# A hybrid decoder step on one Trainium2 core: one sweep of the value table, early one-hot rows, reordered tail norms

## Chip, core and metric

The kernel is written directly for the engines of one core of one Trainium2 chip, with hand-placed semaphores and hand-placed SBUF addresses. The metric is the device time of one execution in microseconds (us).

## What is computed

One layer of a decoder for 256 prompt tokens and 64 decode tokens (8 sequences of 8), model width 2048: an input projection, dilated attention beside a short convolution, an output projection and a layer norm; then a channel mixer that retrieves experts (PEER), a second norm, and a gated per-layer embedding (PLE). The change touches what comes after the first norm, and the norm itself.

```python
def layer_norm(x, g, b):
    xf = x.astype(jnp.float32)
    mu = jnp.mean(xf, -1, keepdims=True)
    var = jnp.mean(jnp.square(xf - mu), -1, keepdims=True)
    return ((xf - mu) * lax.rsqrt(var + LN_EPS) * g + b).astype(x.dtype)
...
    def block(args):
        xt, et, gt = args
        u = u_tab[et]
        h = jnp.einsum('nd,nkd->nk', xt, u, preferred_element_type=jnp.float32)
        a = (gt * jax.nn.gelu(h, approximate=False)).astype(v_tab.dtype)
        return jnp.einsum('nk,nkd->nd', a, v_tab[et])
...
    h = layer_norm(DEEPNORM_ALPHA * h + mixed, ln1_g, ln1_b)
    h = layer_norm(DEEPNORM_ALPHA * h + peer_ffn(h, peer_wq, peer_subkeys, peer_u, peer_v), ln2_g, ln2_b)
    gate = jax.nn.sigmoid(jnp.einsum('btd,de->bte', h, ple_gate))
    return h + gate * jnp.einsum('btp,pd->btd', p_i, ple_proj)
```

There are 16384 experts (128 first keys by 128 second keys); each token uses 128 of them (8 heads of 16). All values are float32.

## The kernel before

Tokens stand in three tiles: tile 0 is the 64 decode tokens, tiles 1 and 2 are 128 prompt tokens each. Each engine has its own program; the order of work is the order in which these programs are written out, and semaphores join them. Products keep float32 precision by splitting each operand into a rounded part ("hi") and a remainder ("lo") and adding three matmuls (split_mm, L1285 to L1287).

After the first norm, the mixer works as follows.

*Prompt dots.* GpSimd gathers one expert row of the first table per token (L501, an indirect DMA of 128 rows of 8 KB) into a ring of seven slots, and VectorE multiplies and sums it with the tokens (prompt_dot, L1133): 256 steps. Into these, VectorE's selection of experts is mixed.

*Builds.* For the value table the prompt tokens are handled densely: a gate matrix of 256 tokens by 16384 experts is built in SBUF (gm, 128 KB per partition), in 64 groups of four tokens: 32 for each prompt tile. For a token, TensorE multiplies a matrix of one-hot rows of the second key (tile one_hot_second, esta) with gated one-hot rows of the first key (tile one_hot_first_gated, emov), both with two buffers (build, L1529). VectorE makes the gated rows (L1149). ScalarE makes the second ones (Abs at L678, then Relu at L683) and copies the result from PSUM into gm (L687); in groups 33, 35, ... VectorE makes the second rows (L1153) and the copy (L1158). The first 32 groups run beside the prompt dots of tile 2, the other 32 after them.

*Dense product.* The gate matrix times the value table, 256 pieces. A piece is 128 rows of the value table by half of its columns (512 KB, tile v_raw, ring of five), loaded by SyncE. The first 128 pieces sweep the table with the left half of the columns and the last 128 sweep it again with the right half, with four PSUM banks as accumulators; between them the sums of the first half are copied out (y0). For each piece ScalarE rounds a strip of the gate matrix (L724, tile gate_matrix_hi) and the piece itself (L728, v_hi, three buffers); VectorE forms the strip's remainder (L1213, gate_matrix_lo); the piece's remainder v_lo is formed by GpSimd for even pieces (L518) and by VectorE for odd ones (L1216); TensorE does 12 matmuls.

*Decode rows.* Beside the dense product the decode tokens' experts are done one row at a time, two rows per token side by side on 128 partitions: 64 gathers of the first table (L509) with a dot each (decode_op, L1194), then a gelu, then 64 gathers of the value table with a scaled sum (L1202). The decode tokens, and later their sums, stand in the other four PSUM banks (ydec). A table DECODE_AT says after which piece each step comes: a dot after every second piece, a sum after every 1.75 pieces from piece 134 on. GpSimd issues the gather of step i + 3 behind step i.

*Tail.* VectorE adds the sums to the residual (add_experts), normalizes the prompt tiles, folds the decode sums and normalizes tile 0 (layer_norm; its root is on ScalarE, L626, layer_norm_root). The PLE product (L1578) and its copies (L739) stand ahead of these roots in ScalarE's program. The normalized tokens are transposed (transposes, L1277) and split (L548, L783); 16 pieces of the gate weight are rounded (L535), their remainders formed by GpSimd (L487), and multiplied; a sigmoid and the final sum follow.

## Time and profile before

| | us |
|---|---|
| median of three runs | 2939.64 |
| the three runs | 2926.61, 2939.64, 2969.9 |
| the profiled execution | 2922.91 |
| its span in the profile | 2921.1 |

The profile is of a single execution. The span runs from the first to the last recorded instruction. Engines are named PE (TensorE; PEld is its weight load), DVE (VectorE), ACT (ScalarE), POOL (GpSimd) and SP (SyncE). A matmul's recorded time overlaps the next one's, so the pace of matmuls is read from the busy time of a stretch divided by their number. "L1213" is line 1213 of the kernel before. An idle time stands in brackets with what ended it.

### The profile page before, as it was taken

Reading aid. Unit: us, or ns where it says so; the run is one execution under the profiler, and the core shown is the slowest. Engines: PE = TensorE matmul, PEld = TensorE weight load, DVE = VectorE, ACT = ScalarE, POOL = GpSimd, SP = SyncE. Lnnn points to the kernel's source line nnn. Section 1 sums busy time; section 2 is a strip of 40 time slices with the busy share of each in tenths; the row PEclk is TensorE's granted clock in tenths of the full one; section 3 lists DMA queues with packets and bytes.
Section 4 is the critical chain, followed back from the end, with each engine's and each line's share of the span. In section 5 each row is a group of like instructions: output and inputs, shape, how many; then the busy total and the mean of one; then the engine's idle time right before and its main releaser. Section 6 shows DMA issues by size and latency. Waiting matters only on the chain.

```text
span 2921.1 us, 30024 instructions
## 1 busy us (share of the span) xinstructions
PE 1997.2 (68%) x11494; PEld 1589.5 (54%) x11494; DVE 1878.7 (64%) x2674; ACT 929.2 (32%) x1305; POOL 1421.9 (49%) x612
## 2 busy tenths in 40 slices
PE   7999988999896960000002222699999888888588
PEld 6889965555585960000001111577777666666277
DVE  1007341222014268999999999988989899896512
ACT  2222233344222220000002222655555445454222
POOL 4556620000253536766866767155555455454144
PEclk9999996787897985555555555999999999999799
DMA  9887878999978688999998989199999799897344
GB/s 332 301 301 291 326 238 237 254 246 276 297 263 320 244 297 354 400 365 389 418 389 310 366 341 401 59 354 345 359 353 351 282 329 337 321 340 240 122 150 173
DMA packets 162122, 881.72 MB, mean 302 GB/s; under 512 B 18562, under 2 KB 20162, under 8 KB 104292
## 3 DMA queue, kind: packets, MB, share of 16 engines
q1 hardware_dynamic: 106724, 477.70, 47.6%
q0 software_dynamic: 55296, 402.68, 35.4%
q8 instruction: 62, 1.02, 0.1%
q14 instruction: 40, 0.33, 0.0%
HBM read 871.28 MB, written 141.63 MB: 347 GB/s over the span
## 4 chain that ended last, share of the span: by engine, by line
issue 35%; DVE 26%; PE 15%; POOL 13%; DMA 8%; ACT 1%; POOLq 0%; DVEq 0%; ACTq 0%
DVE expert_rows L1133 14%; DMA v_raw<-in_peer_v 7%; POOL w_lo L487 7%; PE psum L1285 5%; PE psum L1287 5%; PE psum L1286 5%; POOL expert_rows L501 3%; POOL v_lo L518 3%; DVE psum L1202 2%; DVE one_hot_first_gated L1149 2%; DVE gate_matrix_lo L1213 1%; ACT v_hi L728 1%; DMA expert_rows<-in_peer_u,experts 1%; DVE v_lo L1216 1%; POOL expert_rows L509 0%
## 5 line engine op out<-in xcount | busy, mean ns | idle before, releaser
L487 POOL TENSOR_TENSOR w_lo<-w_raw,w_hi 128x2048 fp32r<-128x2048 f32 x80 | 373.6, 4671 | 683.8 <-ACT w_hi L535 683.8
L501 POOL DMA_INDIRECT expert_rows<-in_peer_u,experts x256 | 522.4, 2041 | 230.7 <-DVE expert_rows L1133 115.8
L1133 DVE SCALAR_TENSOR_TENSOR expert_rows<-expert_rows,x_tokens 128x2048 f32<-128x2048 f32 x256 | 572.5, 2286 | 13.7 <-DMA expert_rows<-in_peer_u,experts 13.3
L1285 PE MATMUL psum<-v_hi,gate_matrix_hi 128*128 128x512 f32 x1024 | 415.4, 406 | 76.2 <-POOL v_lo L518 68.0
L518 POOL TENSOR_TENSOR v_lo<-v_raw,v_hi 128x1024 fp32r<-128x1024 f32 x128 | 312.2, 2439 | 255.9 <-ACT v_hi L728 255.0
L1286 PE MATMUL psum<-v_lo,gate_matrix_hi 128*128 128x512 f32 x1024 | 409.7, 400 | 0.0
L1287 PE MATMUL psum<-v_hi,gate_matrix_lo 128*128 128x512 f32 x1024 | 409.3, 400 | 0.0
L1213 DVE TENSOR_TENSOR gate_matrix_lo<-gate_matrix,gate_matrix_hi 128x256 fp32r<-128x256 f32 x256 | 271.8, 1066 | 63.5 <-ACT gate_matrix_hi L724 62.4
L728 ACT ACTIVATE v_hi<-v_raw 128x1024 fp32r<-128x1024 f32 x256 | 269.5, 1053 | 117.1 <-DMA v_raw<-in_peer_v 116.6
L535 ACT ACTIVATE w_hi<-w_raw 128x2048 fp32r<-128x2048 f32 x80 | 153.2, 1917 | 437.9 <-PE psum L1287 403.6
L1285 PEld LDWEIGHTS psum<-v_hi,gate_matrix_hi 128*128 128x128 f32 x1024 | 195.3, 191 | 146.7 <-issue 101.5
L1529 PE MATMUL psum<-one_hot_first_gated,one_hot_second 128*128 128x128 f32 x512 | 104.4, 368 | 236.0 <-DVE one_hot_first_gated L1149 221.2
L724 ACT ACTIVATE gate_matrix_hi<-gate_matrix 128x256 fp32r<-128x256 f32 x256 | 173.2, 677 | 273.2 <-PE psum L1287 270.6
L1529 PEld LDWEIGHTS psum<-one_hot_first_gated,one_hot_second 128*128 128x128 f32 x512 | 89.5, 263 | 251.0 <-DVE one_hot_first_gated L1149 244.4
L1287 PEld LDWEIGHTS psum<-v_hi,gate_matrix_lo 128*128 128x128 f32 x1024 | 195.3, 191 | 48.2
L1286 PEld LDWEIGHTS psum<-v_lo,gate_matrix_hi 128*128 128x128 f32 x1024 | 195.8, 191 | 44.8
L1285 PE MATMUL psum<-act_T_hi,w_hi 128*128 128x320 f32 x640 | 199.1, 311 | 3.8 <-POOL w_lo L487 2.4
L1216 DVE TENSOR_TENSOR v_lo<-v_raw,v_hi 128x1024 fp32r<-128x1024 f32 x128 | 185.2, 1447 | 23.6 <-ACT v_hi L728 22.9
L1287 PE MATMUL psum<-act_T_hi,w_lo 128*128 128x320 f32 x640 | 197.8, 309 | 0.0
L1286 PE MATMUL psum<-act_T_lo,w_hi 128*128 128x320 f32 x640 | 197.8, 309 | 0.0
L1285 PE MATMUL psum<-w_hi,act_T_hi 128*128 128x512 f32 x480 | 188.7, 393 | 5.9 <-POOL w_lo L487 4.4
L1510 PE MATMUL psum<-identity,expert_part 128*128 128x128 f32 x2 | 0.7, 449 | 278.4 <-DVE row_max L1100 278.4
(289 smaller groups left out, 3557.3 us busy)
## 6 DMA issues: line engine op xcount, KB each, us to landing
v_raw<-in_peer_v SPq DMA_DIRECT2D x256, 512.0 KB
out<-in_state_attn_k SPq DMA_DIRECT2D x64, 1020.0 KB, 7.4
out<-in_state_attn_v SPq DMA_DIRECT2D x64, 1020.0 KB, 17.6
w_raw<-in_w_in SPq DMA_DIRECT2D x48, 1024.0 KB, 5.3
keys_old<-in_state_attn_k SPq DMA_DIRECT2D x16, 1536.0 KB, 17.7
values_old<-in_state_attn_v SPq DMA_DIRECT2D x8, 3072.0 KB, 17.3
keys_last<-in_state_attn_k SPq DMA_DIRECT2D x8, 2048.0 KB, 13.8
values_last<-in_state_attn_v SPq DMA_DIRECT2D x8, 2048.0 KB, 20.4
```

What stands on the lines that cost most here:

```text
L487: nc.gpsimd.tensor_tensor(l_, r_, h_.bitcast(f32), ALU.subtract).then_inc(w_lo_ready, 1)
L501: pool.indirect_dma_start(ring[n % NSLOT][:, :], None, u_tab, bass.IndirectOffsetOnAxis(idx_p[:, n // PAIRS, n % PAIRS:n % PAIRS + 1], 0)) ...
L518: nc.gpsimd.tensor_tensor(vlo[m % RL][:, :], vrl[m % RL][:, :], vhi[m % HS][:, :].bitcast(f32), ALU.subtract).then_inc(vl_p, 1)
L724: A(ghs[:, m % ST, :], gm[:, :, m % NK], ACT.Copy).then_inc(ah_ok, 1)
L728: A(vhi[m % HS][:, :], vrl[m % RL][:, :], ACT.Copy).then_inc(vh_ok, 1)
L1133: V.scalar_tensor_tensor(out=g, in0=g, scalar=1.0, in1=xt[:, t, :], op0=ALU.mult, op1=ALU.mult, accum_out=hdot[:, t, j:j + 1]).then_inc(u_ ...
L1213: V.tensor_tensor(gls[:, m % ST, :], gm[:, :, m % NK], ghs[:, m % ST, :].bitcast(f32), ALU.subtract).then_inc(al_ok, 1)
L1216: V.tensor_tensor(vlo[m % RL][:, :], vrl[m % RL][:, :], vhi[m % HS][:, :].bitcast(f32), ALU.subtract).then_inc(vl_d, 1)
L1285: MM(out, lh, rh, start=start, stop=False)
L1286: MM(out, lh, rl, start=False, stop=False)
L1287: return MM(out, ll, rh, start=False, stop=stop)
L1529: m = MM(PS[:, g % 4, j * NK:(j + 1) * NK], esta[:, g % 2, j, :], emov[:, g % 2, j, :], start=True, stop=True)
```

## The change

1. The dense product sweeps the value table once. Piece m is now block m // 2 with column half m % 2, and all eight PSUM banks accumulate: four for each half. The strip of the gate matrix is rounded and subtracted once per block, ahead of its even piece. The copies between the halves go. The rings move: v_raw has four slots at 136 KB and one at 176 KB, in the place of the gated one-hot rows.
2. The decode tokens stay in SBUF (ydec is now tile x_tokens, first part) instead of PSUM. For the sums they are scaled in place by the residual's factor, and the fold and the addition of the second half come at the end of the dense loop. Steps of the sums come after every 27/16 pieces.
3. The second one-hot rows of groups 32 to 47 are made by ScalarE during groups 24 to 31, two groups at a time, in the place in gm that the group's result will take. Of groups 48 to 63 VectorE does every fourth.
4. A layer norm's last three passes become two.
5. In the tail the roots of the prompt norms stand ahead of the PLE copies on ScalarE, and the decode norm stands between the transposes of the two prompt tiles.

```diff
-        ydec = PS[:, 4:8, :].rearrange("p a c -> p (a c)")
-
-        by_dve = lambda g: g >= GROUPS // 2 and g % 2 == 1
+        ydec = xt[:, 0, :]
+
+        early = lambda g: GROUPS // 2 <= g < GROUPS * 3 // 4
+        by_dve = lambda g: g >= GROUPS * 3 // 4 and g % 4 == 3
+
+        def second_one_hot(g, j):
+            return gm[:, EG * g + j, :] if early(g) else esta[:, g % 2, j, :]
...
-        W_AT = {134 + (7 * i) // 4: 64 + i for i in range(64)}
+        W_AT = {134 + (27 * i) // 16: 64 + i for i in range(64)}
...
             for m in range(PIECES):
+                if m == 0:
+                    sp.wait_ge(u_free, 128)
                 if m == 2:
-                    sp.wait_ge(u_free, 128)
+                    sp.wait_ge(u_free, 256)
                 if m == 4:
-                    sp.wait_ge(u_free, 256)
+                    sp.wait_ge(ab_mm, GROUPS)
                 if m >= RL:
                     sp.wait_ge(vd_used, m - RL + 1)
-                sp.dma_start(vrl[m % RL][:, :], v_rows[:, m % NK, m // NK, :]).then_inc(v_raw[m % RL], 16)
-
-            sp.wait_ge(d_free, 128)
-            sp.dma_start(xt2[:, 1:3, :], yp_v).then_inc(x2_in, 16)
-            sp.dma_start(xt2[0:TS, 0, :], ys_v).then_inc(x2_in, 16)
-            sp.wait_ge(al_ok, PIECES)
+                sp.dma_start(vrl[m % RL][:, :], v_rows[:, m // 2, m % 2, :]).then_inc(v_raw[m % RL], 16)
+                if m == 250:
+                    sp.wait_ge(d_free, 128)
+                    sp.dma_start(xt2[0:TS, 0, :], ydec[TS:128, :]).then_inc(fold_in, 16)
+                    sp.dma_start(xt2[:, 1:3, :], yp_v).then_inc(x2_in, 16)
+
+            sp.wait_ge(al_ok, NK)
             sp.dma_start(plew[:, :, :], wple_v).then_inc(ple_in, 16)
+            sp.wait_ge(xd_ok, 1)
...
+                if g >= GROUPS // 4 * 3 // 2:
+                    for x in range(2):
+                        one_hots(GROUPS // 2 + 2 * (g - GROUPS // 4 * 3 // 2) + x)
...
             for m in range(PIECES):
-                if m == NK + ST - 1:
-                    act.wait_ge(vd_used, NK)
-                    A(y0[:, 0, :], PS[:, 0:2, :].rearrange("p a c -> p (a c)"), ACT.Copy).then_inc(y0_a, 1)
+                k = m // 2
                 if m == GELU_AT:
                     dots_gelu(2, 0, 64)
-                if m >= ST:
-                    act.wait_ge(vd_used, m - ST + 1)
-                A(ghs[:, m % ST, :], gm[:, :, m % NK], ACT.Copy).then_inc(ah_ok, 1)
+                if m % 2 == 0:
+                    if k >= ST:
+                        act.wait_ge(vd_used, 2 * (k - ST) + 2)
+                    A(ghs[:, k % ST, :], gm[:, :, k], ACT.Copy).then_inc(ah_ok, 1)
+                if m >= HS:
+                    act.wait_ge(vd_used, m - HS + 1)
...
+            layer_norm_root(3)
+            layer_norm_root(4)
             act.wait_ge(ple_in, 48)
...
+            for t in range(3):
+                ple_T_copy(t)
+            ple_copies(0, 12)
+            transposed_hi(2, 0, 4)
+            layer_norm_root(5)
+            transposed_hi(2, 4, 8)
             hi(80, 0, W_GATE)
             hi(81, 1, W_GATE)
-            transposed_hi(2, 0, 8)
-            layer_norm_root(5)
             transposed_hi(2, 8, 12)
...
-                link(V.tensor_scalar(x, x, mv[0:r, 0:1], std[0:r, 1:2], ALU.subtract, ALU.mult))
-                link(V.tensor_tensor(x, x, gb[0:r, 0, :], ALU.mult))
-                V.tensor_tensor(x, x, gb[0:r, 1, :], ALU.add).then_inc(ln_ok, 1)
+                link(V.scalar_tensor_tensor(out=x, in0=x, scalar=mv[0:r, 0:1], in1=gb[0:r, 0, :],
+                                            op0=ALU.subtract, op1=ALU.mult))
+                V.scalar_tensor_tensor(out=x, in0=x, scalar=std[0:r, 1:2], in1=gb[0:r, 1, :],
+                                       op0=ALU.mult, op1=ALU.add).then_inc(ln_ok, 1)
...
-                        V.memset(ydec, 0.0).then_inc(y_zero, 1)
+                        V.tensor_scalar(ydec[0:TS, :], ydec[0:TS, :], ALPHA, None, ALU.mult)
+                        V.memset(ydec[TS:128, :], 0.0).then_inc(y_zero, 1)
...
             for m in range(PIECES):
-                if m == NK + ST - 1:
-                    dve.wait_ge(vd_used, NK)
-                    V.tensor_scalar(y0[:, 1, :], PS[:, 2:4, :].rearrange("p a c -> p (a c)"), 1.0, None, ALU.mult).then_inc(y0_d, 1)
-                dve.wait_ge(ah_ok, m + 1)
-                V.tensor_tensor(gls[:, m % ST, :], gm[:, :, m % NK], ghs[:, m % ST, :].bitcast(f32), ALU.subtract).then_inc(al_ok, 1)
-                if m % 2 == 1:
+                k = m // 2
+                if m % 2 == 0:
+                    dve.wait_ge(ah_ok, k + 1)
+                    V.tensor_tensor(gls[:, k % ST, :], gm[:, :, k], ghs[:, k % ST, :].bitcast(f32), ALU.subtract).then_inc(al_ok, 1)
+                else:
...
                 if m in DECODE_AT:
                     decode_op(DECODE_AT[m])
+            dve.wait_ge(d_free, 128)
+            dve.wait_ge(fold_in, 16)
+            xd = xt2[0:TS, 0, :]
+            V.tensor_tensor(xd, xd, ydec[0:TS, :], ALU.add).then_inc(xd_ok, 1)
...
-            transposed_lo(2, 0, 8)
...
+            transposed_lo(2, 0, 4)
+            dve.wait_ge(xd_ok, 1)
             layer_norm(5, 0, ln2)
-            transposed_lo(2, 8, 12)
+            transposed_lo(2, 4, 12)
...
-                        i = split_mm(PS[:, 2 * t + c, :], (ghs[:, m % ST, tc], gls[:, m % ST, tc]),
-                                     (vhi[m % HS][:, cc], vlo[m % RL][:, cc]), m % NK == 0, m % NK == NK - 1)
+                        i = split_mm(PS[:, 4 * h + 2 * t + c, :], (ghs[:, k % ST, tc], gls[:, k % ST, tc]),
+                                     (vhi[m % HS][:, cc], vlo[m % RL][:, cc]), k == 0, k == NK - 1)
```

How this moves instructions, at the three places of which the prediction speaks. VectorE's program at the start of the dense product, before (names carry the number of a buffer):

```order
L1213 TENSOR_TENSOR gate_matrix_lo<-gate_matrix,gate_matrix_hi 128x256
L1194 SCALAR_TENSOR_TENSOR expert_rows_99,dots<-expert_rows_99,psum 128x2048
L1213 TENSOR_TENSOR gate_matrix_lo<-gate_matrix,gate_matrix_hi 128x256
L1216 TENSOR_TENSOR v_lo_116<-v_raw_111,v_hi_121 128x1024
L1213 TENSOR_TENSOR gate_matrix_lo<-gate_matrix,gate_matrix_hi 128x256
L1194 SCALAR_TENSOR_TENSOR expert_rows_100,dots<-expert_rows_100,psum 128x2048
```

The same place after the change (L1230 is what was L1213, L1211 what was L1194, L1233 what was L1216):

```order
L1230 TENSOR_TENSOR gate_matrix_lo<-gate_matrix,gate_matrix_hi 128x256
L1211 SCALAR_TENSOR_TENSOR expert_rows_97,dots<-expert_rows_97,x_tokens 128x2048
L1233 TENSOR_TENSOR v_lo_113<-v_raw_108,v_hi_118 128x1024
L1230 TENSOR_TENSOR gate_matrix_lo<-gate_matrix,gate_matrix_hi 128x256
L1211 SCALAR_TENSOR_TENSOR expert_rows_98,dots<-expert_rows_98,x_tokens 128x2048
```

One of two strip subtractions per pair of pieces is gone, and the decode dot reads x_tokens (SBUF) in the place of psum.

VectorE's program where the decode sums begin, before:

```order
L1199 MEMSET psum 128x2048
L1202 SCALAR_TENSOR_TENSOR psum<-expert_rows_100,dots,psum 128x2048
L1213 TENSOR_TENSOR gate_matrix_lo<-gate_matrix,gate_matrix_hi 128x256
L1216 TENSOR_TENSOR v_lo_115<-v_raw_110,v_hi_120 128x1024
L1202 SCALAR_TENSOR_TENSOR psum<-expert_rows_101,dots,psum 128x2048
L1213 TENSOR_TENSOR gate_matrix_lo<-gate_matrix,gate_matrix_hi 128x256 x2
L1216 TENSOR_TENSOR v_lo_117<-v_raw_112,v_hi_122 128x1024
```

After the change, the same place (L1220 is what was L1202):

```order
L1216 TENSOR_SCALAR x_tokens<-x_tokens 64x2048
L1217 MEMSET x_tokens 64x2048
L1220 SCALAR_TENSOR_TENSOR x_tokens<-expert_rows_98,dots,x_tokens 128x2048
L1233 TENSOR_TENSOR v_lo_112<-v_raw_107,v_hi_117 128x1024
L1220 SCALAR_TENSOR_TENSOR x_tokens<-expert_rows_99,dots,x_tokens 128x2048
L1230 TENSOR_TENSOR gate_matrix_lo<-gate_matrix,gate_matrix_hi 128x256
L1233 TENSOR_TENSOR v_lo_114<-v_raw_109,v_hi_119 128x1024
```

Here too every second strip subtraction is gone, a scaling of the 64 decode tokens has come ahead of the sums, and the sums read and write x_tokens.

ScalarE's program behind the last piece, before, from the last PLE copies on:

```order
L739 ACTIVATE ple_out<-psum 64x512
L739 ACTIVATE ple_out<-psum 128x512 x2
L626 ACT_TABLE_LOAD
L626 ACTIVATE ln_std<-ln_var_eps 128x1 x2
L535 ACTIVATE gate_w_hi<-gate_w_raw 128x2048 x2
L548 ACTIVATE out_T_hi<-psum 128x4x128 x8
L626 ACTIVATE ln_std<-ln_var_eps 128x1
L548 ACTIVATE out_T_hi<-psum 128x4x64 x4
```

After the change, from the last rounded piece to the first PLE copies:

```order
L738 ACTIVATE v_hi_117<-v_raw_107 128x1024
L632 ACT_TABLE_LOAD
L632 ACTIVATE ln_std<-ln_var_eps 128x1 x2
L746 ACTIVATE ple_T<-psum 128x2x64
L746 ACTIVATE ple_T<-psum 128x2x128 x2
L753 ACTIVATE ple_out<-psum 64x512
L753 ACTIVATE ple_out<-psum 128x512 x2
```

And from the last PLE copies on:

```order
L753 ACTIVATE ple_out<-psum 128x512 x2
L554 ACTIVATE out_T_hi<-psum 128x4x128 x4
L632 ACTIVATE ln_std<-ln_var_eps 128x1
L554 ACTIVATE out_T_hi<-psum 128x4x128 x4
L541 ACTIVATE gate_w_hi<-gate_w_raw 128x2048 x2
L554 ACTIVATE out_T_hi<-psum 128x4x64 x4
```

The two roots of the prompt norms (ln_std) have moved ahead of the PLE work, and the rounding of the first two gate weight pieces (gate_w_hi) behind the rounding of the prompt tokens (out_T_hi).

## Rows read from the trace of the kernel before

**Rows 1.** Stretches: length, busy us of PE, PEld, DVE, ACT, POOL; PEclk, DMA share, GB/s

```profile
1887.00:2287.00 400.00, 382.51 (x1600) 300.30 (x1601) 353.43 (x332) 221.54 (x269) 227.27 (x132) 0.99 0.93 341
2287.00:2660.00 373.00, 321.28 (x1307) 248.49 (x1306) 346.36 (x226) 179.59 (x218) 198.55 (x116) 0.97 0.90 325
2660.00:2703.00 43.00, 40.42 (x168) 32.17 (x167) 24.25 (x22) 19.46 (x24) 14.70 (x6) 0.96 0.64 200
```

**Rows 2.** One line's instructions: shortest/median/longest ns, first and last start

```profile
L1194 DVE SCALAR_TENSOR_TENSOR expert_rows<-expert_rows,psum x64: 2265/2276/2292, 1884.6 to 2259.3; 128x2048 f32<-128x2048 f32 x64
...
L1202 DVE SCALAR_TENSOR_TENSOR psum<-expert_rows,dots,psum x64: 2332/2343/2367, 2287.5 to 2664.7; 128x2048 f32<-128x2048 f32 x64
```

**Rows 3.** Chain of waits in the dot stretch: start, us, what ended last

```profile
2155.30 8.88 DMA v_raw<-in_peer_v
2164.20 1.07 ACT v_hi L728
2165.34 2.38 POOL v_lo L518
```

**Rows 4.** VectorE and GpSimd in order of time, dot stretch: start, us, engine

```profile
2109.58 0.61 DVE L1213 TENSOR_TENSOR gate_matrix_lo<-gate_matrix,gate_matrix_hi 128x256 fp32r<-128x256 f32 x1 [0.46 <-ACT gate_matrix_hi L724]
2110.11 2.28 DVE L1194 SCALAR_TENSOR_TENSOR expert_rows<-expert_rows,psum 128x2048 f32<-128x2048 f32 x1
...
2112.39 2.25 DVE L1213 TENSOR_TENSOR gate_matrix_lo<-gate_matrix,gate_matrix_hi 128x256 fp32r<-128x256 f32 x1
...
2111.85 2.40 POOL L518 TENSOR_TENSOR v_lo<-v_raw,v_hi 128x1024 fp32r<-128x1024 f32 x1 [3.38 <-ACT v_hi L728]
```

**Rows 5.** The same view in the sum stretch

```profile
2319.95 1.20 DVE L1216 TENSOR_TENSOR v_lo<-v_raw,v_hi 128x1024 fp32r<-128x1024 f32 x1
2321.08 2.75 DVE L1213 TENSOR_TENSOR gate_matrix_lo<-gate_matrix,gate_matrix_hi 128x256 fp32r<-128x256 f32 x1
2323.75 2.34 DVE L1202 SCALAR_TENSOR_TENSOR psum<-expert_rows,dots,psum 128x2048 f32<-128x2048 f32 x1
...
2320.82 2.62 POOL L518 TENSOR_TENSOR v_lo<-v_raw,v_hi 128x1024 fp32r<-128x1024 f32 x1
```

**Rows 6.** One line's instructions: the convolution, and GpSimd's issues of gathers

```profile
L853 DVE SCALAR_TENSOR_TENSOR conv_u<-conv_z,conv_weights,conv_u x16: 555/557/4959, 348.4 to 368.9; 128x336 f32<-128x336 f32 x16
...
L501 POOL DMA_INDIRECT expert_rows<-in_peer_u,experts x256: 937/1908/2938, 1098.6 to 1809.1; - x128
...
L509 POOL DMA_INDIRECT expert_rows<-in_peer_u,experts_decode_packed x64: 1007/1032/2246, 1817.6 to 2245.4; - x64
```

**Rows 7.** VectorE and ScalarE in order of time, second half of the builds

```profile
1833.64 2.13 DVE L1149 TENSOR_SCALAR one_hot_first_gated<-iota,expert_parts_T,expert_weights_T 128x128 f32<-128x128 f32 x8
...
1837.07 2.14 DVE L1149 TENSOR_SCALAR one_hot_first_gated<-iota,expert_parts_T,expert_weights_T 128x128 f32<-128x128 f32 x8
...
1832.68 1.28 ACT L678 ACTIVATE one_hot_second<-iota,expert_parts_T 128x128 f32<-128x128 f32 x4 [0.78 <-PE psum L1529]
1833.98 0.63 ACT L683 ACTIVATE one_hot_second<-one_hot_second 128x512 f32<-128x512 f32 x1
1834.52 0.58 ACT L687 ACTIVATE gate_matrix<-psum 128x512 f32<-128x512 f32 x1
```

**Rows 8.** Groups by line: passes of the layer norms, busy us, mean ns, idle before

```profile
L1000 DVE TENSOR_TENSOR x_tokens<-x_tokens,ln_gain_bias 128x2048 f32<-128x2048 f32 (+1 forms) x3 | 6.9, 2290 | 0.1
...
L999 DVE TENSOR_SCALAR x_tokens_again<-x_tokens_again,ln_mean_var,ln_std 128x2048 f32<-128x2048 f32 (+1 forms) x3 | 4.0, 1344 | 0.1
```

**Rows 9.** The tail in order of time, and the gate weights' group

```profile
2713.45 24.43 PE L1578 MATMUL psum<-ple_weights,ple_T 128*64 128x512 f32 x48 [0.47 <-ACT ple_T L734]
...
2740.07 0.16 DVE L998 RECIPROCAL ln_std<-ln_std 128x1 f32<-128x1 f32 x1 [20.79 <-ACT ln_std L626]
...
2794.74 0.80 PE L1285 MATMUL psum<-gate_w_hi,out_T_hi 128*128 128x512 f32 x1 [3.93 <-POOL gate_w_lo L487]
...
L487 POOL TENSOR_TENSOR gate_w_lo<-gate_w_raw,gate_w_hi 128x2048 fp32r<-128x2048 f32 x16 | 77.1, 4824 | 128.8 <-ACT gate_w_hi L535 128.8
```

More of the change, by code:

```diff
@@ L285, in decoder_step, with hots_act @@
         W_MAIN, W_GATE = (raw, whi, wlo), (graw, ghi, glo)
-        ydec = PS[:, 4:8, :].rearrange("p a c -> p (a c)")
-        by_dve = lambda g: g >= GROUPS // 2 and g % 2 == 1
+        ydec = xt[:, 0, :]
[3 more added lines that the diff above has]
+            return gm[:, EG * g + j, :] if early(g) else esta[:, g % 2, j, :]
+        def hots_act(g):
+            return sum(not by_dve(x) and not early(x) for x in range(g + 1))
         def builds_act(g):
@@ L728, in _, with ple_T_copy @@
                 A(vhi[m % HS][:, :], vrl[m % RL][:, :], ACT.Copy).then_inc(vh_ok, 1)
+            layer_norm_root(3)
+            layer_norm_root(4)
             act.wait_ge(ple_in, 48)
-            for t in range(3):
+            def ple_T_copy(t):
                 c0, r = TILES[t]
```

110 lines of the change are left out of this document (48 added, 62 removed).

## Prediction

> **What bounds the kernel now.** The stage the change touches most is the dense product with the value table, 256 pieces of half a table block each, so I read busy time by stretch first. [rows 1] are its two long stretches and its end: while the decode dots are formed (the dot stretch), while the decode sums are formed (the sum stretch), and the last pieces. TensorE is busy 96% of the first, 86% of the second. VectorE is at 88% and 93%, the DMA engines at 93% and 90%. Nothing is far from its limit, and the limit changes between the two stretches.
>
> The first and last decode step of each stretch give its pace [rows 2]. Dots: 63 steps in 2259.3 - 1884.6 = 374.7 us, 5.95 us each, and one step comes every two pieces. Sums: 63 steps in 2664.7 - 2287.5 = 377.2 us, 5.99 us each, one step every 1.75 pieces. TensorE's own need is 24 matmuls a pair: 382.51 us over 1600 of them [rows 1] gives 5.74 us. So the dots run within 4% of TensorE, and the sums, with 1.75 pieces to a step (5.0 us by that price), do not.
>
> What ends last in the dot stretch is in the chain of waits: load of a piece 8.88 us, its rounding 1.07, its remainder on GpSimd 2.38, then TensorE [rows 3]. The sum 12.3 us stands against the four pieces that pass between the release of a slot and its next use, 11.5 us at TensorE's price. In the sum stretch VectorE is what the others wait for, as follows.
>
> **The port that VectorE and GpSimd share.** In [rows 4] GpSimd's remainder runs from 2111.85 to 2114.25. VectorE's decode dot, which has one operand in PSUM, runs its normal 2.28 us over the beginning of it. The next VectorE instruction, a subtraction with both inputs in SBUF, takes 2.25 us where the same one took 0.61 at 2109.58. In [rows 5] the same subtraction takes 2.75 us: GpSimd, which had been waiting, got in at the end of the instruction before. So it loses 2.75 - 0.61 = 2.14 us, and that is the price of one GpSimd remainder to a VectorE whose next instruction reads two SBUF tensors.
>
> The change moves the decode operand from PSUM to SBUF (the tile x_tokens). The decode step then reads two SBUF tensors. A scalar_tensor_tensor of that form is in [rows 6]: L853, normally 0.557 us, takes 4.959 at worst, beside GpSimd's w_lo. GpSimd suffers too: the gather's issue takes 1.032 us in the decode steps (PSUM operand) and 1.908 in the prompt dots (two SBUF operands).
>
> The Trainium skill states this as a rule (SBUF — State Buffer, section "Who interferes with whom"): a VectorE instruction with two SBUF inputs and a GpSimd instruction that reads SBUF exclude each other for the whole instruction. The trace agrees (2.25 against 0.61 us). By that rule the decode step loses the cover it has now, and the sum is the -13 us below; without the rule it is Rival 1's -60.
>
> **Part 1, one sweep.** Removed: 128 of 256 roundings of the gate matrix on ScalarE and 128 subtractions on VectorE, the two copies of the first half's sums, and the stop of TensorE between the halves. TensorE's 3072 matmuls and the bytes stay.
>
> Dots. VectorE's own steps a pair, taken from start to start: subtraction 0.53 (2109.58 to 2110.11), decode dot 2.28 (2110.11 to 2112.39) [rows 4], remainder of the odd piece 1.13 (2319.95 to 2321.08) [rows 5]. They were 2 x 0.53 + 2.28 + 1.13 = 4.47, part of GpSimd's 2.40 hidden under the dot. They become 3.94, but nothing is hidden any more: plus 2.14, 6.08 us. That is above TensorE's 5.74, so VectorE together with the port sets the pace. Since four limits lie within 10% of each other, I add 2%: 6.2 us. 63 x (6.2 - 5.95) = +16 us. Bounds: TensorE's 5.74 (-13 us); and 7.3 if the port's wait falls in the load loop of [rows 3] (Rival 2).
>
> Sums. By the same prices a piece costs VectorE half of (1.13 + 2.14 + 2 x 0.53) now, and 1.75 pieces and a 2.28 step make 1.75 x 2.17 + 2.28 = 6.07; 5.99 was measured, so the prices hold there. Afterwards a piece costs half of (1.13 + 2.14 + 0.53) = 1.90, and with a step every 27/16 pieces 1.6875 x 1.90 + 2.28 = 5.49. The DMA would be at 0.90 x 5.99/5.49 = 98%, hence 5.6. 63 x (5.6 - 5.99) = -25 us. Lower bound, the DMA at 100%: a step needs 1.05 + 1.6875 x 0.524 = 1.93 MB against 1.97 MB now, 0.90 x 5.99 x 0.98 = 5.3 (-43 us). Upper 6.4, if every odd step has the chain remainder 1.20, decode step 2.34, issue 1.91, remainder 2.62 [rows 5, 6] before the next piece (+26 us).
>
> Between the stretches the copies of the sums go (-3 us), and a scaling of the decode tokens comes (about the 1.3 us of [rows 8], inside that). As the sums finish four pieces earlier in the order, four more pieces follow the last step: 4 x 2.87 = +11 us. Dense product: +16 - 25 - 3 + 11 = -1 us.
>
> **Part 2, early one-hots.** Before, two groups take 3.43 us (1833.64 to 1837.07), VectorE having no gap; 32 groups take 55 us [rows 7]. Groups 32 to 47 now need VectorE for the gated rows alone, 2.13/2 = 1.06 us, and matmuls behind them: I take 1.3. In groups 48 to 63 ScalarE makes three of four one-hots (1.28 + 0.63) and three of four copies (0.58): 3 x 2.49 = 7.5 us for four groups. 16 x 1.3 + 4 x 7.5 = 51 us, -3 us (from -8 to +5). The 16 early one-hots, 31 us of ScalarE, lie beside VectorE's last prompt dots, where ScalarE is idle most of the time; without that cover they would cost those 31 us. The first four value loads start later but still during those dots, and the fifth, now after the last build, is not needed until four pieces have run.
>
> **Part 3, norms.** Three full passes become two: 1.34 + 2.29 + 2.29 becomes 2 x 2.29 us [rows 8]. In the first norm TensorE waits for each tile: 3 x 1.34 = -4 us (0 to -5.5).
>
> **Part 4, tail.** Before, the first norm's root stands behind twelve PLE copies: VectorE waits 20.79 us [rows 9]. Now the roots come first, and both prompt norms are done some 30 us sooner. But the PLE product (24.43 us) is then late: it waits for ScalarE until the second root, about 19 us after the dense end, and ends about 45 after it. Next come transposes (about 5), the decode norm between them (about 8: statistics, root and two passes of 2.29), and only then ScalarE's rounding of the gate weights (about 2) and GpSimd's remainder (4.82 [rows 9]): the first gate piece at about 63, both pieces for prompt tiles to 74, decode transposes and tile to 82, rounding and remainder of the third piece to about 86.5 us. It started at 2794.74, 91.3 us after the dense end near 2703.4. So -5 us (from -12 to +8): the stall moves from VectorE to the PLE product.
>
> **Sum.** -1 - 3 - 4 - 5 = -13 us on the profiled 2922.91: 2910. The three runs shown have a median of 2939.64, 17 us above that execution; on it, 2927 us. About 2% (59 us) is what a measurement of this kernel can tell from no change, so I forecast no change.
>
> **Rivals.** 1: the decode step does not suffer from the port as L853 does, since the lost time falls in VectorE's waits. Then dots run at 5.74 (-13), sums at the DMA's 5.3 (-43), and with -3 + 11 - 12 the sum is -60: 2880 us. For it: GpSimd starts its remainder as soon as the rounding is done, and VectorE has idle time in the dots. Against it: 3.94 + 2.14 exceeds 5.74, so VectorE will have no idle time. 2, slower: the port's wait falls on the load loop. GpSimd waits for a decode step to end before its remainder: 8.88 + 1.07 + 2.28 + 2.38 = 14.6 us over four pieces, 7.3 a pair: 63 x 1.35 = +85. Sums at 6.4: +26. With -3 + 11 - 12: +107, 3047 us. With the sums at 6.4 it exceeds 2% from about 6.5 us a pair on. For it: that loop is already what ends last. Against it: the load's 8.88 us is mostly queueing at a 93% busy DMA, and shrinks when the pace drops. 3: no effect at all, the builds and tail giving nothing because the next wait stands right behind: 2940 us, within 2%.
>
> **Chances.** Forecast 0.64, Rival 3 0.15, Rival 1 0.11, Rival 2 0.10. Faster by over 2% 0.11, within 0.79, slower 0.10. The range goes just past Rival 1's time below; above it takes in dots at 7.1 us a pair with the sums as forecast (+72 - 25 - 3 + 11 - 12 = +43): 2875 to 2985.
>
> **What would show it.** Right: decode steps 6.1 to 6.3 us apart in the dots and 5.5 to 5.7 in the sums; some decode steps of 4 to 4.5 us instead of all at 2.28; the gather's issue near 1.9 us; TensorE below 96% in the dots; the wait for ScalarE's root gone, the PLE product later. Wrong: dots at 5.7 with decode steps all near 2.28 (Rival 1), or above 6.5 with TensorE waiting for GpSimd's remainder (Rival 2).

## The result, and the profile after

The kernel after the change takes 2972.89 us (median of 20 runs, 2956.7 to 2993.13), the kernel before it 2937.57 us (median of 20 runs beside them): 1.0137 times as long, 95% interval 1.011 to 1.0164. That is 35 us slower where 13 us less were forecast; it lies within 2%, but it is a real difference in the other direction. Ratios with an interval are estimates over the runs without a few slow ones, and can differ by up to 0.003 from the quotient of the two medians (here 1.012). The profiled execution's span is 2961.4 us against 2921.1.

Where the 40.3 us between the two spans came from, by the starts of the first and last matmul of the dense product:

| part | before | after | difference | forecast |
|---|---|---|---|---|
| until the dense product starts | 1887.6 | 1881.2 | -6.4 | -7 (builds, norms) |
| dot stretch, first to last dot | 374.7 | 411.2 | +36.5 | +16 |
| last dot to first sum step | 28.2 | 24.8 | -3.4 | -3 |
| sum stretch, first to last step | 377.2 | 384.2 | +7.0 | -25 |
| last sum step to the end of the dense product | 38.3 | 52.8 | +14.5 | +11 |
| dense product in all | 815.5 | 868.3 | +52.8 | -1 |
| from there to the end | 218.1 | 211.9 | -6.2 | -5 |

(The rows inside the dense product leave out -1.7 us: in the kernel after, the first dot starts 4.7 us ahead of the first matmul, before it was 3.0.) All of the loss is in the dense product, and it is in both of its long stretches.

The stretches of the kernel after, with the columns of [rows 1]:

```profile
1881.00:2297.00 416.00, 388.80 (x1536) 280.24 (x1536) 411.75 (x256) 170.32 (x192) 267.08 (x129) 0.99 0.91 319
2297.00:2702.00 405.00, 342.99 (x1344) 265.84 (x1344) 316.58 (x181) 149.73 (x168) 255.61 (x118) 0.93 0.85 306
```

In the dots VectorE is now busy 411.75 of 416 us, 99%, where it was 88%; TensorE fell from 96% to 93%. In the sums it is the reverse: VectorE fell from 93% to 78% (316.58 of 405), TensorE is at 85%, the DMA at 85%, and the granted clock of TensorE at 0.93 (0.97 before). There nobody is near a limit, so the time is in waits.

The decode steps and GpSimd's two kinds of work, by line, with the columns of [rows 2] (L1211 is the dot that was L1194, L1220 the sum step that was L1202, L514 the gather's issue, L523 GpSimd's remainder):

```profile
L1211 DVE SCALAR_TENSOR_TENSOR expert_rows<-expert_rows,x_tokens x64: 2269/4968/4987, 1876.5 to 2287.7; 128x2048 f32<-128x2048 f32 x64
...
L1220 DVE SCALAR_TENSOR_TENSOR x_tokens<-expert_rows,dots,x_tokens x64: 2332/2340/4993, 2312.5 to 2696.7; 128x2048 f32<-128x2048 f32 x64
...
L514 POOL DMA_INDIRECT expert_rows<-in_peer_u,experts_decode_packed x64: 1690/1692/2245, 1812.9 to 2273.3; - x64
L514 POOL DMA_INDIRECT expert_rows<-in_peer_v,experts_decode_packed x64: 939/1045/2824, 2279.8 to 2681.9; - x64
...
L523 POOL TENSOR_TENSOR v_lo<-v_raw,v_hi x128: 2355/2410/5283, 1877.0 to 2739.9; 128x1024 fp32r<-128x1024 f32 x128
```

The median dot takes 4.97 us; all were 2.28 before [rows 2]. Dots are (2287.7 - 1876.5)/63 = 6.53 us apart (5.95 before, 6.2 forecast), sum steps (2696.7 - 2312.5)/63 = 6.10 (5.99 before, 5.6 forecast). In the sums the median step is as short as ever; there GpSimd's remainder takes up to 5.28 us, and VectorE pays too: counted in the trace, 12 of the 64 steps, 26 of VectorE's 53 remainders and 20 of GpSimd's 53 are lengthened.

VectorE and GpSimd in order of time in the dot stretch, the same view as [rows 4]:

```profile
2103.66 0.61 DVE L1230 TENSOR_TENSOR gate_matrix_lo<-gate_matrix,gate_matrix_hi 128x256 fp32r<-128x256 f32 x1
2104.19 4.95 DVE L1211 SCALAR_TENSOR_TENSOR expert_rows<-expert_rows,x_tokens 128x2048 f32<-128x2048 f32 x1
...
2109.07 1.21 DVE L1233 TENSOR_TENSOR v_lo<-v_raw,v_hi 128x1024 fp32r<-128x1024 f32 x1
...
2102.87 1.69 POOL L514 DMA_INDIRECT expert_rows<-in_peer_u,experts_decode_packed  x1 [2.44 <-DVE expert_rows L1211]
2104.59 2.39 POOL L523 TENSOR_TENSOR v_lo<-v_raw,v_hi 128x1024 fp32r<-128x1024 f32 x1
```

GpSimd ends its remainder at 2106.98, the dot ends at 2109.14, 2.16 us later: nearly the whole dot lies behind the remainder. GpSimd issues the next gather when a dot ends (2102.87), then starts the remainder, and the next dot stands there at the same moment. So the two meet in nearly every pair (60 of the 64 dots are lengthened), 2.69 us lost each time (4.97 - 2.28).

The chain of waits there (start, us, what ended last) is only VectorE, over and over:

```profile
2104.27 4.88 DVE expert_rows L1211 x2
2109.14 1.14 DVE v_lo L1233
2110.28 0.53 DVE gate_matrix_lo L1230
```

4.88 + 1.14 + 0.53 = 6.55 us a pair. The load loop of [rows 3] has gone from it. TensorE does wait for GpSimd's remainder, but 0.3 us at the longest (waits of 1885 to 2290: us in total, times, longest):

```profile
PE psum L1298 <- POOL v_lo L523: 15.8, 57, 0.3
```

The sum stretch, VectorE, GpSimd, ScalarE and TensorE in order of time:

```profile
2409.82 2.33 DVE L1220 SCALAR_TENSOR_TENSOR x_tokens<-expert_rows,dots,x_tokens 128x2048 f32<-128x2048 f32 x1
2412.08 1.21 DVE L1233 TENSOR_TENSOR v_lo<-v_raw,v_hi 128x1024 fp32r<-128x1024 f32 x1
2413.21 0.58 DVE L1230 TENSOR_TENSOR gate_matrix_lo<-gate_matrix,gate_matrix_hi 128x256 fp32r<-128x256 f32 x1
2413.70 4.40 DVE L1220 SCALAR_TENSOR_TENSOR x_tokens<-expert_rows,dots,x_tokens 128x2048 f32<-128x2048 f32 x1
2422.53 1.23 DVE L1233 TENSOR_TENSOR v_lo<-v_raw,v_hi 128x1024 fp32r<-128x1024 f32 x1 [4.43 <-ACT v_hi L738]
...
2409.63 1.04 POOL L514 DMA_INDIRECT expert_rows<-in_peer_v,experts_decode_packed  x1 [3.63 <-DVE x_tokens L1220]
2410.69 5.26 POOL L523 TENSOR_TENSOR v_lo<-v_raw,v_hi 128x1024 fp32r<-128x1024 f32 x1
...
2421.44 1.06 ACT L738 ACTIVATE v_hi<-v_raw 128x1024 fp32r<-128x1024 f32 x1 [7.46 <-PE psum L1300]
...
2416.10 0.76 PE L1298 MATMUL psum<-v_hi,gate_matrix_hi 128*128 128x512 f32 x1 [4.12 <-POOL v_lo L523]
```

GpSimd's remainder had to wait for the gather's issue, and that 3.63 us for a decode step. When it starts at 2410.69, VectorE is inside a step with two SBUF inputs, goes on with two more such instructions, and the remainder ends only at 2415.95. TensorE waits 4.12 us for that remainder, ScalarE 7.46 us for TensorE to free a slot, and VectorE then 4.43 us for ScalarE. TensorE's wait has a second price. The stretches before and behind it, with the columns of [rows 1]:

```profile
2405.00:2411.90 6.90, 5.75 (x24) 4.42 (x24) 6.90 (x4) 2.62 (x3) 3.25 (x3) 1.00 0.89 291
...
2416.10:2421.20 5.10, 5.10 (x12) 4.03 (x13) 2.00 (x1) 0.00 (x0) 5.07 (x2) 0.51 0.51 161
```

Behind the wait the granted clock is 0.51, the lower of its two levels (1.2 GHz in the place of 2.4), and 12 matmuls take 5.10 us where 24 took 5.75. Over the whole sum stretch 110 of 1256 matmuls run at this pace, 0.427 us apart in the place of 0.234; before the change it was 46 of 1323. That is some 21 us against 9 (an estimate from these counts; part of it may lie beside other waits).

The waits of 2310 to 2705 (us in total, times, longest) tell the same:

```profile
ACT v_hi L738 <- PE psum L1300: 163.5, 69, 9.0
POOL expert_rows L514 <- DVE x_tokens L1220: 109.8, 37, 4.3
ACT v_hi L738 <- DMA v_raw<-in_peer_v: 85.7, 31, 5.6
DVE v_lo L1233 <- ACT v_hi L738: 81.3, 38, 4.6
...
PE psum L1298 <- POOL v_lo L523: 61.7, 31, 4.8
```

### The profile page after: what moved, and what is told of

The parts are those of the page before. It is cut to its first block, busy times and chain, and to the rows that moved or that the text cites. A ratio compares the mean times of both kernels' runs of the same rounds, so it can differ in the third digit from the quotient of the medians.

```text
span 2961.4 us, 29896 instructions
## 1 busy us (share of the span) xinstructions
PE 2029.5 (69%) x11494; PEld 1591.6 (54%) x11494; DVE 1867.5 (63%) x2481; ACT 871.9 (29%) x1247; POOL 1519.0 (51%) x612
## 3 DMA queue, kind: packets, MB, share of 16 engines
q8 instruction: 62, 1.02, 0.1%
## 4 chain that ended last, share of the span: by engine, by line
DVE 35%; issue 34%; POOL 13%; PE 13%; DMA 3%; ACT 1%; POOLq 0%; DVEq 0%; ACTq 0%
DVE expert_rows L1151 14%; DVE expert_rows L1211 10%; POOL w_lo L492 7%; PE psum L1298 4%; PE psum L1299 4%; PE psum L1300 4%; POOL expert_rows L506 3%; DMA v_raw<-in_peer_v 3%; DVE v_lo L1233 2%; POOL v_lo L523 2%; DVE one_hot_first_gated L1167 1%; DVE x_tokens L1220 1%; DVE gate_matrix_lo L1230 1%; PE psum L1544 1%; DMA expert_rows<-in_peer_u,experts 1%
## 5 line engine op out<-in xcount | busy, mean ns | idle before, releaser
L1151 DVE SCALAR_TENSOR_TENSOR expert_rows<-expert_rows,x_tokens 128x2048 f32<-128x2048 f32 x256 | 572.3, 2286 | 12.9 <-DMA expert_rows<-in_peer_u,experts 12.4
L1298 PE MATMUL psum<-v_hi,gate_matrix_hi 128*128 128x512 f32 x1024 | 428.3, 418 | 98.1 <-POOL v_lo L523 84.7
L523 POOL TENSOR_TENSOR v_lo<-v_raw,v_hi 128x1024 fp32r<-128x1024 f32 x128 | 350.4, 2737 | 113.8 <-ACT v_hi L738 111.5
L1211 DVE SCALAR_TENSOR_TENSOR expert_rows<-expert_rows,x_tokens 128x2048 f32<-128x2048 f32 x64 | 307.0, 4797 | 0.0
L1233 DVE TENSOR_TENSOR v_lo<-v_raw,v_hi 128x1024 fp32r<-128x1024 f32 x128 | 207.4, 1621 | 120.1 <-ACT v_hi L738 120.1
L1544 PE MATMUL psum<-one_hot_first_gated,one_hot_second 128*128 128x128 f32 x384 | 87.1, 399 | 227.4 <-DVE one_hot_first_gated L1167 217.3
L1544 PEld LDWEIGHTS psum<-one_hot_first_gated,one_hot_second 128*128 128x128 f32 x384 | 75.0, 291 | 239.5 <-DVE one_hot_first_gated L1167 226.9
L1299 PE MATMUL psum<-w_lo,act_T_hi 128*128 128x512 f32 x480 | 187.9, 392 | 0.0
```

The source lines that it names most:

```text
L523: nc.gpsimd.tensor_tensor(vlo[m % RL][:, :], vrl[m % RL][:, :], vhi[m % HS][:, :].bitcast(f32), ALU.subtract).then_inc(vl_p, 1)
L1151: V.scalar_tensor_tensor(out=g, in0=g, scalar=1.0, in1=xt[:, t, :], op0=ALU.mult, op1=ALU.mult, accum_out=hdot[:, t, j:j + 1]).then_inc(u_ ...
L1211: V.scalar_tensor_tensor(out=g, in0=g, scalar=1.0, in1=ydec, op0=ALU.mult, op1=ALU.mult, accum_out=hdot[:, 0, i:i + 1]).then_inc(d_free, 1)
L1233: V.tensor_tensor(vlo[m % RL][:, :], vrl[m % RL][:, :], vhi[m % HS][:, :].bitcast(f32), ALU.subtract).then_inc(vl_d, 1)
L1298: MM(out, lh, rh, start=start, stop=False)
L1299: MM(out, lh, rl, start=False, stop=False)
```

## The experiments

Theory: the decode steps lost time because both their inputs now lie in SBUF, where such an instruction and GpSimd's remainder shut each other out. Rival: the order of the single sweep itself (ScalarE's strips, slots, loads), with the long decode steps only a symptom.

**1. The kernel after with one SBUF input per decode step.** The two inputs become one. The products with the decode tokens and the weighted sums are left out, and a step writes one number per partition in the place of 2048.

```
-V.scalar_tensor_tensor(out=g, in0=g, scalar=1.0, in1=ydec, op0=ALU.mult, op1=ALU.mult, accum_out=hdot[:, 0, i:i + 1])
+V.tensor_reduce(hdot[:, 0, i:i + 1], g, AX, ALU.add)
...
-V.scalar_tensor_tensor(out=ydec, in0=g, scalar=hdot[:, 0, i - 64:i - 63], in1=ydec, op0=ALU.mult, op1=ALU.add)
+V.tensor_reduce(rs[:, 0:1], g, AX, ALU.add)
```

> The changed kernel, but each of the 128 decode steps is a sum over the gathered row alone (one SBUF input, 2048 elements); the products with the decode tokens and the weighted sums of value rows are left out. Port theory (a decode step with two SBUF inputs and GpSimd's remainder of a value piece exclude each other): every decode step takes 2.2 to 2.4 us, GpSimd's remainder stays at 2.4, the dot stretch goes from 6.53 to 5.75 to 5.95 us a pair, the sum stretch from 6.10 to 5.3 to 5.6 us a step; total 80 to 95 us below the changed kernel, some 2880 to 2895 us, 0.98 to 0.985 of the kernel before. Rival (the one sweep itself: the order of the loads, the slot that comes free late, the strip made once per block): paces stay at 6.5 and 6.1 us, total near 2970.

Measured: 2901.87 us against 2952.24 for the kernel before in the same session, 0.9813 (0.9745 to 0.9881). The steps by line:

```profile
L1211 DVE TENSOR_REDUCE dots<-expert_rows x64: 2264/2274/2286, 1890.6 to 2260.0; 128x1 f32<-128x2048 f32 x64
...
L1219 DVE TENSOR_REDUCE row_sum<-expert_rows x64: 2264/2274/2286, 2286.5 to 2631.2; 128x1 f32<-128x2048 f32 x64
...
L523 POOL TENSOR_TENSOR v_lo<-v_raw,v_hi x128: 2348/2404/3207, 1891.1 to 2676.4; 128x1024 fp32r<-128x1024 f32 x128
```

An instruction of the same tile and the same 2.27 us, but with one SBUF input, is never lengthened, and GpSimd's remainder takes at most 3.21 us. Dots are 5.86 us apart, sum steps 5.47, the dense product takes 792.5 us instead of 868.3: as expected. (The time is just over the 2880 to 2895 us expected, the ratio inside its range.) The sweep with its order is still in; so it alone is not what costs the time. That the shorter output is not the reason either is for experiment 2 to show, which leaves the outputs as they were.

**2. The kernel before with two SBUF inputs.** The second operand, in PSUM, is replaced by the gathered row itself.

```
-V.scalar_tensor_tensor(out=g, in0=g, scalar=1.0, in1=ydec, ...
+V.scalar_tensor_tensor(out=g, in0=g, scalar=1.0, in1=g, ...
```

(In the sum step likewise in1=ydec becomes in1=g. The decode tokens and the running sum are left out.)

> The kernel before, with two sweeps, but each decode step takes the gathered row as both tensor inputs, so that both come from SBUF; the decode tokens are left out of the dots and the running sum out of the sums. Port theory: decode dots of 4.5 to 5 us beside GpSimd's remainder, 2 x 0.53 + 1.14 + 4.88 = 7.1 us a pair in the dot stretch (5.95 before), 6.2 to 6.9 us a step in the sum stretch (5.99 before); 60 to 130 us slower, 1.02 to 1.045. Rival (one sweep): nothing changes, 5.95 and 5.99, 1.00.

Measured: 2993.48 us, 1.0113 (1.0051 to 1.0175). The dense product grows from 815.5 to 872.7 us; dots are 6.58 us apart (5.95 before), sum steps 6.35 (5.99). So this one property of the decode steps, put into the kernel before, costs 57 us of dense product in the profiled execution, as much as the whole change did (53). By the medians the kernel is 41 us slower (2993.48 against 2952.24); the profiled execution, 3007 us, was the slowest of its four. The direction is the theory's, the size is not: 60 to 130 us and 1.02 to 1.045 were expected, with dots 7.1 us apart and 4.5 to 5 us long. The dots themselves are hardly longer, by line:

```profile
L1194 DVE SCALAR_TENSOR_TENSOR expert_rows<-expert_rows x64: 2269/2274/4436, 1909.4 to 2323.6; 128x2048 f32<-128x2048 f32 x64
```

VectorE and GpSimd in order of time, dot stretch:

```profile
2105.50 2.74 DVE L1213 TENSOR_TENSOR gate_matrix_lo<-gate_matrix,gate_matrix_hi 128x256 fp32r<-128x256 f32 x1
2108.17 2.27 DVE L1194 SCALAR_TENSOR_TENSOR expert_rows<-expert_rows 128x2048 f32<-128x2048 f32 x1
...
2104.19 1.03 POOL L509 DMA_INDIRECT expert_rows<-in_peer_u,experts_decode_packed  x1 [2.88 <-DVE expert_rows L1194]
2105.25 2.58 POOL L518 TENSOR_TENSOR v_lo<-v_raw,v_hi 128x1024 fp32r<-128x1024 f32 x1
```

What pays is whichever instruction of VectorE is next when GpSimd gets in: here the strip's subtraction, 2.74 instead of 0.61 us, as in [rows 5]; at this place of the dots it was 2.25 before, under the cover of the PSUM operand [rows 4]. The dot only stopped giving cover. Reading the median of the decode step alone one would have called the kernel healthy.

**3 and 4. All remainders on VectorE,** in the kernel after and in the kernel before. GpSimd keeps the gathers alone, and TensorE waits for VectorE's count only. The edit to the kernel after:

```
-if m % 2 == 0:
-    pool.wait_ge(vh_ok, m + 1)
-    nc.gpsimd.tensor_tensor(vlo[m % RL][:, :], ...
...
-                else:
-                    dve.wait_ge(vh_ok, m + 1)
-                    V.tensor_tensor(vlo[m % RL][:, :], ...
+                dve.wait_ge(vh_ok, m + 1)
+                V.tensor_tensor(vlo[m % RL][:, :], ...
```

> The changed kernel, with the remainders of all 256 value pieces on VectorE and none on GpSimd. Port theory: nothing on GpSimd but the gathers' issue is left to exclude; VectorE needs 0.53 + 2 x 1.13 + 2.28 = 5.07 us a pair, less than TensorE's 5.74, so the dot stretch falls to 5.75 to 5.95 us a pair and the sum stretch to 5.0 to 5.5 us a step; 75 to 110 us below the changed kernel, 0.975 to 0.987 of the kernel before. Rival (VectorE's load is what limits, not the port): more work on VectorE, the same time or slower than the changed kernel, 1.01 to 1.04.

> The kernel before, two sweeps and decode operands in PSUM, with the remainders of all 256 value pieces on VectorE. Port theory: VectorE needs 2 x 0.53 + 2 x 1.13 + 2.28 = 5.6 us a pair, just under TensorE's 5.74: dots 5.8 to 6.0 us a pair, sums (1.13 + 0.53) x 1.75 + 2.34 = 5.25, so 5.3 to 5.6 us a step (5.99 before); 10 to 45 us faster, 0.985 to 0.997. What the one sweep is worth without the port is the distance between this kernel and the one before it in this list. Rival (VectorE's load limits): slower than the kernel before, 1.00 to 1.03.

Measured: 2860.89 us, 0.9665 (0.9595 to 0.9735), and 2877.72 us, 0.9727 (0.9669 to 0.9785). The dense product takes 755.7 and 756.6 us. Both are faster than was expected (0.975 to 0.987 and 0.985 to 0.997), the opposite of the rival's slower time. The two stretches in experiment 3, with the columns of [rows 1]:

```profile
1908.00:2290.00 382.00, 376.48 (x1585) 296.12 (x1586) 332.82 (x330) 176.00 (x200) 92.12 (x64) 1.00 0.95 356
2297.00:2630.00 333.00, 320.47 (x1342) 248.31 (x1341) 305.45 (x234) 149.05 (x168) 96.22 (x61) 1.00 0.96 369
```

VectorE's remainder there, by line:

```profile
L1228 DVE TENSOR_TENSOR v_lo<-v_raw,v_hi x256: 1203/1222/1298, 1906.8 to 2657.0; 128x1024 fp32r<-128x1024 f32 x128
```

VectorE does a remainder in 1.22 us and none takes over 1.30, so it does twice the remainders and is still less busy in the dots (332.82 of 382 us) than after the change (411.75 of 416). TensorE is busy 98.6% and 96%, with the DMA at 95% and 96%: TensorE is the bound in the dots and near it in the sums. In the dots of the kernel after, the work that had been given to GpSimd to spare VectorE 1.22 us cost it 2.69 nearly each time. In the kernel before it cost 1.64 us at the meeting of [rows 4] and 2.14 at that of [rows 5]; all that VectorE's instructions lost, added up in that trace, is 55 us over the 64 remainders of its dots, 0.9 us each, and 85 over the 55 of its sums, 1.5 each. So in its dots VectorE was spared a little; what GpSimd cost there is 2.38 us in the load loop of [rows 3] where VectorE takes 1.22 (argued from these rows, not tested apart). Taking the remainders back helps both kernels, and both of these beat both kernels of the case.

**5. The kernel after with the gather's issue behind the next remainder** on GpSimd's queue.

```
+            behind = []
...
+                    while behind:
+                        decode_row(behind.pop(0))
...
-                    decode_row(DECODE_AT[m] + DSLOT)
+                    behind.append(DECODE_AT[m] + DSLOT)
```

> The kernel after the change, with one thing moved on GpSimd's queue: the issue of a decode row's gather stands behind the next remainder instead of ahead of it (128 issues, 128 remainders, same work). Theory A (two costs on top of the exclusion: in the dot stretch the gather issue that runs just ahead of the remainder delays its start past the start of the next dot, and in the sum stretch a remainder stands in the queue behind an issue that waits for a decode step): the loss per remainder falls from 2.69 us to the 2.14 us of the forecast, so a pair in the dot stretch takes 0.53 + 1.14 + 2.28 + 2.14 = 6.1 us instead of 6.53 (-27 us over the stretch), and a step in the sum stretch goes from 6.10 us towards the forecast's 5.6 (-20 to -30 us): time 2915 to 2935, 0.98 to 0.987 of the kernel after the change. Rival B (the exclusion alone sets both paces, wherever the issue stands): paces stay at 6.5 and 6.1, time 2965 to 2980. Rival C (the rows now arrive too late, since three rows of lead shrink by up to two pieces): VectorE waits for gathered rows, paces above 6.6 and 6.2, time over 2990.

Measured: 2949.22 us (12 runs), 1.0042 times the kernel before (1.0012 to 1.0071); that is 0.992 of the kernel after, each taken by the medians (2949.22/2972.89; the two were not run side by side). Dots are 6.30 us apart, sum steps 5.87; the dense product takes 843.9 us, 24 less. Theory A foresaw 6.1 and a step going towards 5.6, with 2915 to 2935 us, Rival B 6.5 and 6.1, with 2965 to 2980: it comes out between, and a part of Rival C is in it. VectorE waits for gathered rows, which it hardly did before (waits of 1900 to 2290 and, second, of 2330 to 2690):

```profile
DVE expert_rows L1216 <- DMA expert_rows<-in_peer_u,experts_decode_packed: 18.5, 17, 2.5
...
DVE x_tokens L1225 <- DMA expert_rows<-in_peer_v,experts_decode_packed: 21.4, 19, 2.4
```

Over 64 steps each these are 0.29 and 0.33 us a step; without them the paces would be about 6.0 and 5.5 (an estimate from these rows, as if nothing else moved), near the forecast's 6.08 and 5.49 before its margins. So the place of the issue in GpSimd's queue was worth about 24 us of the change's loss, net of these waits. The price of one meeting did not fall to 2.14 throughout: the longest dot still takes 4.98 us. How the rest divides between the exclusion and the order is not shown. Experiments 1 and 3 show that no order of GpSimd's queue is needed: without the meeting there is nothing to order.

**6 and 7. Experiments 3 and 4 again, side by side,** to see what the rest of the change is worth.

> The kernel after the change with all 256 remainders on VectorE, none on GpSimd, against the next kernel, which is the kernel before with the same one edit: what the rest of the change (one sweep with eight banks, early one-hot rows, norms, order of the tail) is worth where no instruction of VectorE meets a GpSimd remainder. Theory: in both TensorE is busy 96% of the dense product, which takes 756 us in each, so the sweep itself can give nothing there, and what is left is the builds (-3 us), the tail (-6) and the norms (-4): this one 10 to 16 us below the next, ratio to the kernel before 0.966 to 0.972. Rival (the sweep saves time by itself, five fewer copies and 128 fewer conversions of strips): 25 us or more below the next.

> The kernel before the change with all 256 remainders on VectorE. Theory: 0.972 to 0.978 of the kernel before, 10 to 16 us above the previous kernel. Rival (the sweep saves time by itself): 25 us or more above it.

Measured: 2863.21 us (6 runs), 0.9741 of the kernel before (0.9694 to 0.9787), and 2876.5 us (6 runs), 0.9788 (0.9746 to 0.983). They are 13.3 us apart, as the theory had it (10 to 16; the intervals overlap, so the difference rests on the medians and on the parts below). Both ratios lie just above the ranges expected (0.966 to 0.972 and 0.972 to 0.978), and for the second the interval does not tell whether it is 2% faster. The dense products take 759.4 and 759.8 us: with the remainders on VectorE the single sweep gives the dense product nothing.

## Why the prediction was wrong

**Builds: right.** From the end of the last prompt dot to the end of the last build matmul it is 59.1 us in all four profiled kernels with the old builds (before, experiments 2, 4 and 7) and 55.6 to 55.9 in the five with the new ones: -3.4 us for the -3 forecast (its own terms, 55 - 51, give -4). This stretch tells it and the start of the dense product does not: that start scatters from 1887.6 to 1914.0 over the four with the old code and from 1881.2 to 1908.2 over the five with the new, so the -6.4 of the table above is no evidence by itself.

**Norms: right in size.** Two passes of 2.35 us have taken the place of 1.34 + 2.29 + 2.29 [rows 8], -1.22 us a tile and -3.7 for three (forecast -4). That it reached the end was not shown apart from that scatter.

**Tail: right, step by step.** Rows of the kernel after, in order of time: the root's reciprocal, the PLE product, the third gate piece, as in [rows 9].

```profile
2759.82 0.16 DVE L1015 RECIPROCAL ln_std<-ln_std 128x1 f32<-128x1 f32 x1 [0.27 <-ACT ln_std L632]
...
2768.76 23.90 PE L1591 MATMUL psum<-ple_weights,ple_T 128*64 128x512 f32 x48 [12.13 <-ACT ple_T L746]
...
2834.79 0.80 PE L1298 MATMUL psum<-gate_w_hi,out_T_hi 128*128 128x512 f32 x1 [3.93 <-POOL gate_w_lo L492]
```

The wait for the root fell from 20.79 to 0.27 us, the PLE product came 18.8 us after the dense end (2749.94, when VectorE first reads the sums; forecast 19), the third gate piece 84.9 us after it (forecast 86.5, before 91.3). From the last dense matmul to the end it is 216.5 to 219.0 us in the four kernels with the old tail and 210.5 to 211.9 in the five with the new: -7 us by their means, -5 forecast.

**Dots: the mechanism right, the price too low.** The prediction said that the decode dot loses its cover and that VectorE with the port would set the pace; VectorE is busy 99% and its three instructions are the chain. The term that failed is "plus 2.14, 6.08 us", taken from [rows 5], where GpSimd gets in at the end of VectorE's instruction. Measured is 2.69. In the rows above, the strip's subtraction ends about 2104.27, the remainder starts at 2104.59, when the gather's issue is over, and the dot gets going only behind the remainder: some 0.3 us in which neither did its work. The issue ahead of it took 1.69 us where it was 1.03 [rows 6], and so ends 0.4 us behind the start of the next dot. Counted over all traces, of 82 decode steps with two SBUF inputs that stood like this, with a remainder directly behind the issue, 75 were lengthened; of 16 where a remainder started 0.4 to 0.6 us behind the step with no issue ahead of it, none; of 5 beside such an issue with no remainder behind it, none. 63 x (6.53 - 6.2) = 21 us. Why the dot does not begin in those 0.3 us is not shown.

**Sums: the step that failed.** The prediction took the sum of VectorE's times, 1.6875 x 1.90 + 2.28 = 5.49, because before the change VectorE was busy 93% and what the others waited for, and from the single meeting of [rows 5] it assumed that GpSimd gets in at the next boundary between two instructions. Neither holds after the change. VectorE is busy 78% there, and a remainder waited over two boundaries (5.26 us at 2410.69). What the rows and the waits show in its place is a loop: decode step, gather issue behind it, remainder behind that, TensorE, slot, load or ScalarE, VectorE. That is the mechanism of Rival 2 ("GpSimd waits for a decode step to end before its remainder"), which the prediction had given to the load loop of the dots and in the sums to the upper bound (6.4) alone. It costs 63 x (6.10 - 5.6) = 32 us, the largest miss. The halved clock behind TensorE's waits, which no term of the prediction had, has a part in it: some 12 us more than before (21 against 9, the estimate above). Experiment 5 shows that the queue has a share in it; in experiments 1 and 3, without the meeting, a step takes 5.47 and 5.00 us.

The Trainium skill (SBUF — State Buffer, section "Who interferes with whom") also says that the order of issue decides which of the two is blocked. The prediction did not use it, and the rows above agree only in part. In the sums a remainder that starts during a decode step is blocked (5.26 us at 2410.69); but VectorE's next two instructions start behind it, at 2412.08 and 2413.21, and go first. In the dots the step's record starts 0.40 us ahead of the remainder's, and yet it is the step that is held (4.95 us). Where GpSimd pays, TensorE waits for it: 61.7 us in the sums against 15.8 in the dots.

**The rest.** The pieces behind the last step cost 14.5 us (forecast 11), the gap between the stretches gave 3.4 (forecast 3). So the misses are 21 in the dots, 32 in the sums and 3.5 behind them, less 0.4 in the gap and 1.7 at the start: together the 54 us between -1 and +52.8. Rival 1 (no harm from the port) is refuted by the 4.97 us dots; experiment 1 puts what it would have been at 0.9813, close to its 2880 of 2940 (0.98). Rival 3 is refuted by the interval. The dots at 6.53 us are just past the sign of Rival 2 (above 6.5 with TensorE waiting for the remainder), but its load loop is not in the chain there. Of the signs of being right, the long decode steps, TensorE below 96% and the late PLE product came; the two paces did not, and the gather's issue is at 1.69 us in the dots and 1.05 in the sums where 1.9 was named. The time lies inside the range of 2875 to 2985 us by luck: its upper end was reckoned with dots at 7.1 us and the sums as forecast, and neither came.

## What to carry to other kernels

Before an operand is moved from PSUM to SBUF, look at what GpSimd does beside the instruction that reads it: the 2.27 us steps with one SBUF input, a sum or a product with an operand in PSUM, were cover for GpSimd, with two it is a meeting, and the loss may show on a neighbour (0.61 to 2.74 us) or on GpSimd (2.41 to 5.26 us) rather than on the instruction that was changed. One SBUF input is not always cover: in the kernel before, a pass of the first norm that takes 1.35 us took 2.79 in the one tile that met GpSimd's remainder of a weight:

```profile
L999 DVE TENSOR_SCALAR x_tokens<-x_tokens,ln_mean_var,ln_std x3: 1345/1345/2789, 916.5 to 936.9; 128x2048 f32<-128x2048 f32 x2, 64x2048 f32<-64x2048 f32 x1
```

A share of elementwise work on GpSimd must be priced by what it takes from VectorE and by who waits for GpSimd: here up to 2.69 us to spare VectorE 1.22, and taking it back was worth 2 to 3% of the kernel before and 4 to 5% of the kernel after (0.9741 and 0.9665 against 1.0137). When a resource becomes exclusive, sums of busy times no longer give the pace; follow the queue of the engine that can be shut out, and see who waits behind it.
